# A hybrid decoder layer on eight cores: rebuilt prologue, own tokens' rows joined before the transpose, and projections moved ahead of the fifth join level in the last but one round

## The diff under test

In the prologue, head 0's units come in the order GK, T0, GV, T1, T2, T3, MK, MV, the first of them in two halves, the first half ahead of the last quarter of the input. The gates are computed from the raw input in plain float32 with the 32 gate columns in two row groups (16 matmuls in place of 48) and spread to their rows by one more matmul. The input is squared into a buffer of its own instead of in place, and the squares are summed by 8 matmuls instead of 4, two of the four groups between the gate matmuls. A few matmuls on constants (`keep_busy`) are added. Several small steps go from VectorE to GpSimd or ScalarE. For every head, the two row groups of the own tokens' product were brought together by the matmul that transposed them; now ScalarE copies one group, VectorE adds the other (`merge_rows`) and the transposes are plain. In round 6 the projection parts all come before join level 5, and each later gap has one output part.

```diff
-DENSE_ROUND = ["ss", 3, "kk", "trk", 3, "p1", 2, "q1", 2, "p2", 2, "q2", 2, "p3", 2, "q3", "trv", "m_trk", "m_sc", 4,
-               "p4", 2, "q4", 5, "p5", 2, "q5", "m_trv", 5, "p6", 2, "q6", "m_num", 4,
-               "w0", 1, "s1", 1, "x1", 2, "w1", 1, "s2", 1, "x2", 2, "w2", 1, "o", 2, "st", "m_st", 2, "ms", "m_tro"]
+DENSE_ROUND = ["ss", 4, "kk", "trk", 3, "p1", 3, "q1", 3, "p2", 3, "q2", 3, "p3", 3, "q3", "trv", "m_trk", "m_sc", 6,
+               "p4", 4, "q4", 7, "m_trv", "p5", 1, "q5", 1, "p6", 1, "q6", "m_num", 1,
+               "w0", 1, "s1", 1, "x1", 1, "w1", 1, "s2", 1, "x2", 1, "w2", 1, "o", 1, "st", "m_st", 2, "ms", "m_tro"]
...
+FIRST_ORDER = (GK, T0, GV, T1, T2, T3, MK, MV)
+FIRST_TQ_AT = 27
+SQUARES_AT = 6
+RCOL_AT = 24
...
             for q in range(4):
+                if q == 3:
+                    (a, b), at = parts_of(0)[0], RAW_AT[0]
+                    sp.dma_start(raw[at][:, a:b], A["w_in"][0][:, a:b]).then_inc(arrival(0, 0)[0], 16)
                 sp.dma_start(x_t[:, 4 * q:4 * q + 4, :], A["x_t"][:, 4 * q:4 * q + 4, :]).then_inc(x_in[q], 16)
...
-                if u == 0:
+                if u == unit(0, MK):
                     sp.dma_start(cst[:, :], A["table"]).then_inc(const_in, 16)
...
-                runner(ev, h)("t", q_rows[:, :], psum[0:LO + HQ, 2, :], ACT.Copy, dep=False)
+                need(act, (a_dve, 0, "rcol"))
+                runner(ev, h)("t", q_rows[:, :], psum[LO:LO + HQ, 2, :], ACT.Copy, dep=False, scale=r_own[LO:LO + HQ, 0:1])
...
-            need(pe, (a_dve, 0, "wgl"))
+            def keep_busy(n):
+
+                mm(psum[:, 5, 0:n], warm[:, 0:P], warm[:, 0:n])
+
+            need(pe, (a_pool, 0, "warm"))
+            for _ in range(3):
+                keep_busy(512)
+            need(pe, (a_dve, 0, "wgn"))
             for k in range(KT):
                 if k % 4 == 0:
-                    need(pe, (a_dve, 0, f"xn{k // 4}"))
-                ins = all_tokens(psum[0:GATE_ROWS, 7, 0:TU], wg_hi[:, k, :], wg_lo[:, k, :], k, k == 0, k == KT - 1)
-            ins.then_inc(*a_pe.step("gates"))
-            for part in range(DONE[T0]):
+                    if k == 4:
+                        keep_busy(256)
+                    elif k:
+                        squares(k // 4 - 2)
+                    pe.wait_ge(x_in[k // 4], 16)
+                rows = slice(LO * (k % 2), LO * (k % 2) + 4 * H)
+                ins = mm(psum[rows, 7, 0:TU], wg_raw[:, k, :], x_t[:, k, :], k < 2, k >= KT - 2)
+            ins.then_inc(*a_pe.step("sums"))
+            for _ in range(3):
+                keep_busy(256)
+            for part in range(8):
+                if part == SQUARES_AT:
+                    squares(2)
+                    squares(3).then_inc(*a_pe.step("ss"))
+                    pe.wait_ge(spread_in, 16)
+                    need(pe, (a_act, 0, "sums"))
+                    mm(psum[0:GATE_ROWS, 4, 0:TU], spread_r[:, :], gates[0:GATE_SUMS, :]).then_inc(*a_pe.step("gates"))
                 unit_part(0, part)
...
                 for q in range(4):
-                    ins = mm(psum[:, 2, q * HQ:q * HQ + HQ], q_rows[:, q * P:q * P + P], sel_r[:, :])
+                    ins = pe.transpose(psum[:, 2, q * HQ:q * HQ + HQ], q_rows[:, q * P:q * P + P], ident[0:HQ, 0:HQ])
...
+            def merge_rows(h):
+
+                need(dve, (ev, h, "t"))
+                runner(n_rows, h)("t", stt, q_rows[:, :], psum[0:HQ, 2, :], r_own[0:HQ, 0:1], q_rows[:, :], ALU.mult, ALU.add, dep=False)
```

More of the change, by code:

```diff
@@ L75 @@
 GATE_ROWS = 3 * QUAD + H
+GATE_SUMS = LO + 4 * H
 def extents(lv):
@@ L126, in constant_tables @@
     scan = np.stack([np.broadcast_to(1 - start, (H, T)), np.broadcast_to(1 - tile_start, (H, T))], 1)
+    spread = np.zeros((GATE_SUMS, GATE_ROWS))
+    for n in range(4):
+        for r in range(H):
+            spread[[n * H + r, LO + n * H + r], QUAD * n + r] = 1
     f = lambda x: np.ascontiguousarray(x, dtype=np.float32)
-    return f(np.concatenate(out, 1)), at, joins, f(scan)
+    return f(np.concatenate(out, 1)), at, joins, f(scan), f(spread)
 def valid_rows(core):
@@ L183, with unit, parts_of_head @@
 T0, T1, T2, T3 = T_UNITS
+FIRST_ORDER = (GK, T0, GV, T1, T2, T3, MK, MV)
 DONE = [2, 10, 12, 14, 16, 24, 32, 40]
 TQ_AT = 18
-ROWS_AT = 31
-COLS_AT = 34
+FIRST_TQ_AT = 27
+SQUARES_AT = 6
+RCOL_AT = 24
+ROWS_AT = 33
+COLS_AT = 37
+def unit(h, kind):
+    return 8 * h + (FIRST_ORDER.index(kind) if h == 0 else kind)
+def parts_of_head(h):
+    return [(kind, at) for kind in (FIRST_ORDER if h == 0 else range(8)) for at in range(2 if kind in T_UNITS else 8)]
 RAW_SLOTS, HI_SLOTS = 13, 2
 LATE_RAW = 4 + HI_SLOTS
+SQ_SLOTS = 3
 H_ST = 3
@@ L220 @@
 RAW_AT, RAW_BEFORE = places(RAW_SLOTS, LATE_RAW, (MIX_AT,) + STATES_AT)
-RAW_USE = [RAW_AT[:u + 1].count(RAW_AT[u]) for u in range(UNITS)]
-SPLIT = [8 * h + i for h in range(H) for i in (GK, GV, MK, MV)]
+RAW_USE = [RAW_AT[1:u + 1].count(RAW_AT[u]) for u in range(UNITS)]
+SPLIT = [unit(h, i) for h in range(H) for i in (GK, GV, MK, MV)]
 HI_COUNT = {u: 2 * n for n, u in enumerate(SPLIT)}
@@ L263, in sem @@
             return ctx.enter_context(nc.semaphore(name))
+        sq_w = ExitStack()
+        sb("below_sq", [P, (RAW_SLOTS - SQ_SLOTS) * 2048], F32, sq_w)
+        x_sq = sb("x_sq", [P, KT, TU], F32, sq_w)
+        sq_w.close()
         raw_w = ExitStack()
@@ L379, in build_layer @@
         raw_in = [sem(f"raw_in{i}") for i in range(RAW_PLACES)]
+        first_in = [sem(f"first_in{i}") for i in range(2)]
         last_in = [sem(f"last_in{i}") for i in range(LAST_PARTS)]
@@ L382, in build_layer @@
         x_in = [sem(f"x_in{i}") for i in range(4)]
-        norms_in, const_in, small_in, joins_in, gates_in, states_in, x_own_in = (sem(n) for n in (
-            "norms_in", "const_in", "small_in", "joins_in", "gates_in", "states_in", "x_own_in"))
+        norms_in, spread_in, const_in, small_in, joins_in, gates_in, states_in, x_own_in = (sem(n) for n in (
+            "norms_in", "spread_in", "const_in", "small_in", "joins_in", "gates_in", "states_in", "x_own_in"))
         rows_out, rows_in = sem("rows_out"), [sem(f"rows_in{i}") for i in range(2)]
         stored, states_out, y_stored, ffn_pads = sem("stored"), sem("states_out"), sem("y_stored"), sem("ffn_pads")
[L388 to L392, removed]
+        a_pool = Steps(sem("a_pool"), "warm eps uo0 uo1 uo2 uo3 zst zcs pads zcol ngg kh cg")
+        a_act = Steps(sem("a_act"), "uh0 sq0 uh1 sq1 uh2 uh3 sq2 sq3 sums ln r ea abs exp ln1 bexp eg end gown egi bc iexp em wl kh hb")
+        a_dve = Steps(sem("a_dve"), "clear wgn xn0 ad0 xn1 ad1 xn2 xn3 ad2 ad3 gates gb z0 z1 li0 li1 an lf lb sp lfv lgv bsc gsc c t8 mx ng msc rown it wlp wls"
+                      + " gbr nb rcol mo cols")
+        a_pe = Steps(sem("a_pe"), "sums ss gates rcol hb cols")
         ev = Steps(sem("ev"), "t tqq tqs tqz tqm")
@@ L448, in split_hi @@
                 act.wait_ge(unit_done, HI_BEFORE[u] + 1)
-            act.wait_ge(*arrival(u, 0))
+            act.wait_ge(*arrival(u, half if u == 0 else 0))
             at = HALVES[half]
@@ L548, in _ @@
         def _(pool):
-            pool.memset(wg_hi[:, :, :].bitcast(F32), 0.0)
-            pool.memset(wg_lo[:, :, :].bitcast(F32), 0.0).then_inc(*a_pool.step("wgz"))
+            pool.memset(warm[:, :], 1.0 / P).then_inc(*a_pool.step("warm"))
             pool.memset(eps_c[:, 0:1], EPS)
             pool.memset(eps_c[:, 1:2], 1.0).then_inc(*a_pool.step("eps"))
-            need(pool, (a_pe, 0, "ss"))
+            pool.wait_ge(norms_in, 16)
+            for q in range(4):
+                pool.wait_ge(x_in[q], 16)
+                pool.tensor_tensor(four(u_own, q), four(x_t, q)[:, :, TU - HQ:TU], norms[:, 4 * q:4 * q + 4].unsqueeze(2).to_broadcast([P, 4, HQ]),
+                                   ALU.mult).then_inc(*a_pool.step(f"uo{q}"))
+            need(pool, (a_pe, 0, "ss"), (a_pool, 0, "uo3"))
             pool.memset(stage[:, :, 0:HALO], 0.0).then_inc(*a_pool.step("zst"))
@@ L596, in _ @@
             cached_rows(0)
-            need(pool, (a_dve, 0, "egi"), (a_act, 0, "end"), (a_act, 0, "iexp"))
+            need(pool, (a_dve, 0, "gsc"), (a_pool, 0, "zcol"), (n_pool, 0, "pad"))
+            pool.tensor_scalar(src_of(2)[:, 0:T], g_row[:, :], -1.0, None, ALU.mult).then_inc(*a_pool.step("ngg"))
+            for x, z in ((0, P), (P, 2 * P), (2 * P, T - DEC), (T - DEC, T)):
+                ins = pool.tensor_scalar(src_of(5)[:, x:z], g_row[:, x:z], -1.0, g_row[:, z - 1:z], ALU.mult, ALU.add)
+            ins.then_inc(*a_pool.step("kh"))
+            need(pool, (a_dve, 0, "gbr"), (a_act, 0, "iexp"))
             pool.dma_start(rows_d, rows_b[:, :]).then_inc(rows_out, 16)
@@ L601, in _ @@
             need(pool, (a_dve, 0, "cols"))
+            for n in range(4):
+                ins = pool.tensor_scalar(colg[0:OWN, n, :], cols[0:OWN, 2, 5 if n < 2 else 1, :], C("group", OWN)[:, n % 2:n % 2 + 1], None, ALU.mult)
+            ins.then_inc(*a_pool.step("cg"))
```

(114 more changed lines are left out.)

78 lines of the change are left out of this document (36 added, 42 removed).

## The program it belongs to

```python
def mixer(u, st, w_in, b_i, b_f, m_norm, conv_w, A_log, dt_bias, g_norm, w_out, lead, chunk):
    proj = jnp.einsum('btd,dc->btc', u, w_in).astype(f32)
    mq, mk, mv, mo, mi, mf, gq, gk, gv, gz, ga, gb = _split_cols(proj, IN_SIZES)
    ...
    li = mi + b_i.astype(f32)
    lf = jax.nn.log_sigmoid(mf + b_f.astype(f32))
    (C1, n1, m1), hm = chunked_scan(mlstm_chunk, (C0, n0, m0), (qm, heads(mk), heads(mv), li, lf), lead, chunk)
    hm = rmsnorm(hm, m_norm) * jax.nn.sigmoid(heads(mo))

    qkv, buf1 = causal_conv(jnp.concatenate([gq, gk, gv], axis=-1), buf0, conv_w.astype(f32))
    ...
    lg = -jnp.exp(A_log.astype(f32)) * jax.nn.softplus(ga + dt_bias.astype(f32))
    beta = jax.nn.sigmoid(gb)
    S1, og = chunked_scan(gdn_chunk, S0, (qg, kg, heads(cv), lg, beta), lead, chunk)   # triangular solve inside
    og = rmsnorm(og, g_norm) * jax.nn.silu(heads(gz))
    out = jnp.einsum('btc,cd->btd', mix, w_out)

def decoder_layer(x, st, ...):
    u = rmsnorm(x, norm_pre_mix)
    mo, new_st = mixer(u, st, ...)
    x = x + rmsnorm(mo, norm_post_mix)
    u = rmsnorm(x, norm_pre_ffn)
    g, up = _split_cols(jnp.einsum('btd,df->btf', u, w_gate_up), (D_FF, D_FF))
    f = jnp.einsum('btf,fd->btd', jax.nn.silu(g) * up, w_down)
    return x + rmsnorm(f, norm_post_ffn), new_st
```

## The kernel as it stood

| | before |
|---|---|
| time, median of 3 | 831.74 us |
| time of the profiled execution | 831.16 us |
| its span on the slowest core | 829.4 us |
| TensorE (PE) busy | 713.5 us, 86% |
| VectorE (DVE) busy | 283.8 us, 34% |
| ScalarE (ACT) busy | 223.7 us, 27% |
| moved by DMA | 231.74 MB, mean 279 GB/s |
| chain of waits, share of the span | PE 58%, DMA 35%, ACT 3%, SP's queue 2% |

### One profiled run, no edit

How to read it: one execution, slowest core, us unless ns; L and a number is a source line. 1 busy time by engine, 2 the same in 40 slices (tenths; PEclk the granted TensorE clock), 3 DMA queues, 4 the chain that set the end, 5 groups by cost and what they waited for, 6 DMA issues and landing times.

```text
span 829.4 us, 11495 instructions; the slowest of 8 cores (824.3 to 829.4 us)
## 1 busy us (share of the span) xinstructions
PE 713.5 (86%) x4504; PEld 434.1 (52%) x4504; DVE 283.8 (34%) x720; ACT 223.7 (27%) x572; POOL 44.8 (5%) x123
## 2 busy tenths in 40 slices
PE   4999999999999999999989899996666657575765
PEld 3696988879798887969444343321111212121211
DVE  6855574746557464655242320000000000000001
ACT  6543543635345363534222110000000000000000
POOL 1011010202002020100000000000000000000000
PEclk9999999999999999999999899999999999999999
DMA  8999976573646557274999999999999999999996
GB/s 264 341 301 335 316 215 217 155 262 109 204 169 176 209 148 275 104 224 175 318 328 345 329 322 345 345 347 332 333 349 347 334 328 349 345 345 321 352 349 218
DMA packets 34427, 231.74 MB, mean 279 GB/s; under 512 B 4669, under 2 KB 4805, under 8 KB 7237
## 3 DMA queue, kind: packets, MB, share of 16 engines
q1 hardware_dynamic: 32821, 227.17, 79.7%
q0 software_dynamic: 1312, 3.65, 3.4%
q10 hardware_dynamic: 240, 0.19, 0.1%
HBM read 228.50 MB, written 2.49 MB: 279 GB/s over the span
## 4 chain that ended last, share of the span: by engine, by line
PE 58%; DMA 35%; ACT 3%; SPq 2%; DVE 1%; issue 1%; DVEq 0%; ACTq 0%
PE psum L873 35%; DMA raw<-in_w_gate_up 24%; PE psum L877 8%; PE psum L879 7%; PE psum L878 7%; DMA raw_states<-in_w_gate_up 4%; DMA raw<-in_w_down 4%; DMA raw<-in_w_in 3%; ACT sg L641 1%; SPq L527 1%; ACT whi L451 1%; SPq L534 1%; PE psum L999 0%; PE psum L1103 0%; PE psum L1091 0%
## 5 line engine op out<-in xcount | busy, mean ns | idle before, releaser
L873 PE MATMUL psum<-raw,u 128*36 128x512 f32 x672 | 160.6, 612 | 60.2 <-DMA raw<-in_w_gate_up 57.1
L877 PE MATMUL psum<-u_hl,whi 128*128 128x276 f32 x512 | 162.7, 318 | 2.2 <-DVE wlo L457 2.1
L879 PE MATMUL psum<-u_hl,wlo 128*128 128x276 f32 x512 | 149.3, 292 | 0.0
L878 PE MATMUL psum<-u_hl,whi 128*128 128x276 f32 x512 | 149.1, 291 | 0.0
L873 PEld LDWEIGHTS psum<-raw,u 128*36 128x36 f32 x672 | 36.9, 114 | 179.1 <-DMA raw<-in_w_gate_up 104.2
L877 PEld LDWEIGHTS psum<-u_hl,whi 128*128 128x128 f32 x512 | 98.0, 191 | 11.2 <-issue 6.8
L873 PE MATMUL psum<-raw,fh 128*36 128x512 f32 x336 | 79.1, 598 | 25.7 <-DMA raw<-in_w_down 25.6
L878 PEld LDWEIGHTS psum<-u_hl,whi 128*128 128x128 f32 x512 | 98.0, 191 | 0.0
L879 PEld LDWEIGHTS psum<-u_hl,wlo 128*128 128x128 f32 x512 | 97.5, 191 | 0.0
L1229 DVE TENSOR_SCALAR gu_rows<-psum,r_ffn 36x512 f32<-36x512 f32 x11 | 8.3, 757 | 222.7 <-PE psum L873 222.7
L457 DVE TENSOR_TENSOR wlo<-raw,whi 128x1024 fp32r<-128x1024 f32 x64 | 79.8, 1254 | 5.5 <-ACT whi L451 5.4
(11 more groups left out here) (269 smaller groups left out, 741.4 us busy)
## 6 DMA issues: line engine op xcount, KB each, us to landing
raw<-in_w_gate_up SPq DMA_DIRECT2D x84, 1024.0 KB, 32.6
raw<-in_w_in SPq DMA_DIRECT2D x64, 1024.0 KB, 8.2
raw<-in_w_down SPq DMA_DIRECT2D x41, 1024.0 KB, 33.0
raw<-in_w_out SPq DMA_DIRECT2D x16, 1024.0 KB, 7.6
raw_states<-in_w_gate_up SPq DMA_DIRECT2D x4, 1024.0 KB, 32.4
x_t<-in_x_t SPq DMA_DIRECT2D x4, 552.0 KB, 9.3
raw_states<-in_w_down SPq DMA_DIRECT2D x2, 1024.0 KB, 33.7
bcast<-gate_rows POOLq DMA_DIRECT2D x7, 202.5 KB, 6.9
```

What stands on the lines that cost most here:

```text
L873: return pe.matmul(out, a, b, start=start, stop=stop, skip_group_check=True)
L877: pe.matmul(out, w_high, u_hl[:, k, 0, :], start=start, stop=False)
L878: pe.matmul(out, w_high, u_hl[:, k, 1, :], start=False, stop=False)
L879: return pe.matmul(out, w_low, u_hl[:, k, 0, :], start=False, stop=stop)
```

## Measured

The kernel now needs 0.71% less time.

The changed kernel takes 825.74 us against 831.77 us of the kernel before on the same chip: 0.9929 of it, with a 95% interval of 0.9915 to 0.9942, that is 6 us saved. On a second chip, where the kernel before takes 838.47 us, it takes 830.76 us, ratio 0.9914 (0.9897 to 0.9930). Some executions of these kernels run one die at a lower granted clock and take longer; the ratios and the mean spans leave them out.

The account below looks back on a forecast made before the run. Weights' arrival was taken to bound the prologue, TensorE the rounds, and DMA the stretch from about 398 us to the end. Prologue 7.5 plus round 6 2.5 minus merge 1.5 saved 8.5 us: 823.2 us, range 817 to 829.

Parts of the forecast that it names:

- the prologue: Before round 0: an earlier MK was to bring round 0 from 62.2 to 54.6 us; 7.5 us saved.
- round 6: Join levels 5 and 6, their transposes and the numerator leave the way of the last projections; 2.5 us saved.
- the end follows the last projection: From about 398 us DMA is the limit; bringing the last projection forward brings the end forward nearly one for one.
- the late stretch: Prologue, 37 to 62 us: three split units, own tokens' parts and transposes; with GV second, only MK and MV left.
- the matmuls of MK, the third split unit, starting at 39 us: Prologue: MK lands at about 36.7 us, one unit after the one at 34.8, and its matmuls start about 39.
- much as forecast (15.6): Prologue after MK's start: two units 12.6 us, small steps 1.5, low clock about 1.5, round 0 at 54.6.
- VectorE should hold: Prologue: VectorE, 16.29 us busy of 25 before, should hold the earlier round 0, less crisply.
- The merge: VectorE's new merge in each of seven rounds, some 0.2 us each; 1.5 us given back.
- The way to a slower kernel: VectorE's chain keeps round 0 at 62 us, merge holds TensorE 0.8 us in seven rounds; about 834.5 us; slower 0.07.

Follow-up runs that it names:

- the sixth: The kernel before with the rows' merge on VectorE, plain transposes and the new round 6, prologue order, gates and squares as they were: 833.18 us, 0.9939 of before.

## Looking back

### Why the prediction was right and its terms were wrong

The kernel was forecast at 823.2 us, range 817 to 829, and measured 825.74: faster, as forecast, and inside the range. But that the sum came out in the range was luck: errors of opposite sign partly cancelled. The sum had 7.5 us from the prologue, 2.5 from round 6 and 1.5 given back to a new instruction on VectorE. The traces of the kernel before and of the changed one have about 0.35 us from the prologue, 2.9 from round 6 and 2.5 gained, where 1.5 were to be given back.

**What made the kernel faster.** Mainly two things outside the prologue. The last projections of round 6 come ahead of join levels 5 and 6: the kernel before with this order alone took 835.39 us against 838.02, and reached its last projection 2.9 us sooner from round 1 on. And the own tokens' rows, brought together on VectorE, are turned by four plain transposes instead of four float32 matmuls: 0.46 us of TensorE instead of 0.81 in each of seven heads' worth of projections, 2.5 us in all. With these four done as matmuls against the identity the changed kernel took 835.84 us against 838.02 of before and each round was 0.65 us longer; these matmuls took 1.09 us, more than the 0.81 of the kernel before. All but the prologue gave 833.18 us on a chip where the kernel before took 838.47 and the whole change 830.76, that is 5.3 of 7.7 us.

**That the end follows the last projection: right in the main.** The forecast said that from the last projection on DMA is the limit and that what brings it forward brings the end forward nearly one for one. In the profiles of five of the six kernels tried the mean span ended 435.9 to 436.3 us after the start of the last projection matmul, while that start moved between 390.4 and 395.2; the sixth had 437.2. On the chip of the first comparison the two numbers are 431.4 before and 432.8 after: the last projection came 5.6 us earlier, the mean span 4.3 us shorter, the slowest core's span 5.6 and the time 6.0. Why the stretch behind it differs by 1.4 us there is not shown.

**The prologue, forecast at 7.5 us: the step that failed.** Head 0's weights come in units, of which GK, GV, MK and MV serve all tokens and are split before use, and T0 to T3 serve the own tokens only. The forecast took the late stretch to be paced by the weights' arrival, with the matmuls of MK, the third split unit, starting at 39 us. They started at 43.94 us on the slowest core, though ScalarE never waited for MK's arrival in the changed kernel. From there to the end of head 0's projections it took 15.3 us, much as forecast (15.6): what failed is the start of MK. Three things were overlooked.

- The own tokens' parts T1 to T3, 5.3 us of TensorE, used to run while GV was on its way, from 29.99 to 35.3 us on the slowest core. In the new order they run behind GV, where TensorE has work without them. The forecast counted them as in the stretch from 37 us on, and so took TensorE's work ahead of MK for smaller than it was. Head 0's first split matmul does start earlier, at 19.3 us against 23.6 (means of cores), but from there to the end of head 0's projections it is now 39.0 us on every core, where it was 34.1 to 34.8 on those with full clock: T0 (1.9 us) and the last squares with the spread of the gates (2.3 us) have moved behind that start, and TensorE waits 1.4 us for MK's split, where it waited 0.7 to 1.5 us for GV's on those cores before. Work was moved, and TensorE's total, 713.7 us, is what it was.
- MK's split has its place in VectorE's program behind the rows of the gates and behind a copy of the own tokens' factors, which TensorE makes only after T3. In the changed kernel VectorE sat idle for 1.2 us before that copy, and TensorE waited 1.4 us for the split behind it. With 9 of the 12 matmuls of T1 to T3 left out, 2.6 us of TensorE, VectorE was busy on the gates' rows instead: TensorE waited 2.8 us, the clock fell to half on seven of eight cores, and the last projection came no earlier (390.43 against 390.15 us). The forecast had only said that VectorE should hold.
- The stretch that the forecast shortened was read on the slowest core, whose clock had fallen to half, 0.50 from 40 to 45 us; that of one other core was 0.59 there, and six kept 1.00. The mean core ended head 0's projections at 59.0 us, not 61.9. A part of what the forecast meant to save did not exist on most cores. The kernel before on its slowest core, then on core 0:

```profile
40.00:45.00 5.00, 5.00 (x23) 5.00 (x24) 4.31 (x10) 1.86 (x8) 0.67 (x1) 0.50 0.97 331
```

```profile
40.00:45.00 5.00, 5.00 (x42) 5.00 (x41) 4.72 (x12) 2.62 (x9) 0.67 (x1) 1.00 0.99 339
```

What was left, 0.6 us at the end of head 0's projections, was in part given back: round 0 waits for the next head's GK split, which VectorE takes up after the last eviction and the decay rows. The first matmul on it came 4.1 us after head 0's end instead of 2.85 (means). Two things make up the difference. VectorE waited 1.42 us for ScalarE's sigmoid of the values just before, so the eviction began 0.65 us after head 0's end instead of 0.20. And the last of the decay instructions took 0.98 us on every core, where it took 0.26 before; why is not shown.

How much the prologue gave in the end is open between these figures: about 0.35 us in the traces of before and after, and beside the kernel with the old prologue 0.6 us at the last projection, 1.6 us in the mean span and 2.4 us in the time. All are far from 7.5.

**Round 6, forecast at 2.5 us: right, and slightly small.** 2.9 us by the traces, 2.6 us by the time of the kernel with this change alone.

**The merge, forecast to cost 1.5 us: wrong in its sign.** The merge is the new VectorE instruction that adds the two row groups of the own tokens' product ahead of the transposes. At 0.73 us a round, it stood where TensorE had parts to do and held nothing. The forecast did not price what it made possible, the plain transposes. The Trainium skill says on its page "FP8 and Floating Point Precision", section TensorE Precision Notes, that true float32 takes four passes through the array. No run here counts passes; what the trace shows is two records for each such matmul and one for each transpose, and 0.46 us for four transposes against 0.81 and 1.09 for four matmuls. TensorE had no gap in these rounds, so each tenth on it counted.

**The way to a slower kernel** named in the forecast, a prologue that stays where it was and a merge that costs 0.8 us a round, was half true: the prologue did stay nearly where it was, but the merge did not cost.

### What to carry to other kernels

When an engine is full in every round, look first at its small instructions that recur in each: 0.35 us off each of seven rounds was worth nearly as much as the reordering of one round (2.5 against 2.9 us), and at least as much as a rebuilt prologue (0.35 to 2.4 us). A start-up stretch is priced by listing each engine's work behind the last arrival; an earlier first matmul gains nothing if what stood ahead of it now stands behind it, and a split that stands in its engine's program behind an instruction that waits for TensorE cannot start while TensorE is at work on something else. Read such a stretch on all cores before a saving is worked out from it, as the slowest core may be slow by its clock alone.

### What the runs showed of the hardware that was not expected

Four float32 matmuls with 128 stationary columns and 39 moving columns took 0.81 us of TensorE's time with 103 rows of contraction and 1.09 us with 39 rows. The matmuls themselves were not slower: inside the group their records start every 0.11 us in both. The difference lies at the ends. With 103 rows the first weight load starts 0.12 us ahead of its matmul; with 39 rows it starts together with it, 0.09 us late, the second record follows after 0.13 us instead of 0.04, and the projection matmul behind the group comes 0.10 us late. The four transposes, with 39 rows too, have the same late start and end and start every 0.06 us inside. No run was made to find out why.

Two float32 matmuls of the own tokens that write to different row groups of PSUM start 0.007 us apart, and each of their two records takes its turn every 0.43 us. One alone has the same 0.43 us: twelve took 5.3 us, three that each stood alone 2.7 us.

A wait of TensorE of 2.8 us in place of 1.4, around 40 us, on all eight cores, went with a granted clock at half speed on seven of them in the stretch that followed (0.67 to 0.84 as the mean of 40 to 45 us, of the two levels 1.2 and 2.4 GHz), and with full clock on all eight when the wait was 1.4; one of the cores that waited 2.8 us kept full clock. In the kernel before, the two cores whose clock fell there had waited 1.8 and 1.9 us for GV's split, and the six others 0.7 to 1.5 us. The fall took back on most cores what the left-out matmuls gave: from its first split matmul to the end of head 0's projections the core at full clock took 37.9 us and the others 39.2 to 39.4, against 39.0 in the changed kernel. In the changed kernel the low stretch lay at 10 to 20 us, on five of eight cores, in spite of the added matmuls on constants.
